# Decode compression: three rows from four products instead of two rows from three

## The edit

Sub-blocks are dealt into three classes, so that 255 outputs are 3 x 85, and three neighbouring outputs come from four products of 340 columns (four heads times 85). Three products with 340 columns go to one bank each; the fourth is cut in two halves of 170 columns, which share banks 1 and 2. VectorE forms four operands of 340 columns for each step instead of two of 512; two of these (`D2`, `D4`) are double-buffered by step, and the other two are written in place. The first product now takes `D2` and so waits for VectorE. Two derived weights (sum and difference) take the place of one. The hidden rows are three tiles of 340 columns. Their sums are joined by five VectorE operations instead of two, and ScalarE's three sigmoids stand in the first step of the next pass, where two stood before: one at the last product of the pass and one at the start of the next. The second layer runs for class 1, then for classes 0 and 2. The page table is loaded transposed, so that the row list can put sub-blocks in the order of the classes. Some tiles are laid over others, and the reload of four prompt rows comes in the last pass.

```diff
 def hgrn_phase
-            sp.dma_start(keep["pgp"][:], io["pages"].rearrange("o (c g) -> (o c) g", g=NPAGE)).then_inc(pgp_in, 16)
+            sp.dma_start(keep["pgp"][:], io["pages"].rearrange("o (c g) -> g (o c)", g=NPAGE),
+                         allow_slow_non_contiguous=True).then_inc(pgp_in, 16)
...
 def decode_output_phase, TensorE
             def product(s, n):
...
-                if n == 0:
-                    turned_in((s // 2, 1))
-                    if j == 0:
-                        need(pe, kept, m)
-                else:
-                    pe.wait_ge(diff_r, 2 * s + n)
-                    if j == 0:
-                        need(pe, added, 2 * m - 2 + n)
-                left = (ws[:, kind, j], w1[:, kind, j], w1[:, kind, NJ + j])[n]
-                right = (Or, D1, D2)[n][:, s % 4]
-                mm = nc.tensor.matmul(pH[n][:], left, right, start=(j == 0), stop=(j == NJ - 1))
...
+                if j == 0:
+                    if n == 0:
+                        need(pe, kept, m)
+                    else:
+                        need(pe, added, 5 * m - (2, 0)[n - 1] if m else 0)
+                own = lambda t: t.rearrange("p (h n) -> p h n", n=HT)
+                lo, hi = own(pH[n][:, 0:KVH * HT]), own(pH[n][:, KVH * HT:6 * HT])
+                if n == 0:
+                    pe.wait_ge(diff_r, 4 * s + 2)
+                    mm = nc.tensor.matmul(lo, wplus_of(kind, j), D2[:, s % 2], start=first, stop=last)
...
+                elif n == 1:
+                    pe.wait_ge(diff_r, 4 * s + 4)
+                    nc.tensor.matmul(lo, wminus_of(kind, j), x2[:, s % 4], start=first, stop=last,
+                                     skip_group_check=True)
+                    mm = nc.tensor.matmul(hi, w1[:, kind, NJ + j], D4[:, s % 2, 2:4], start=False, stop=last,
+                                          skip_group_check=True)
...
+                    nc.tensor.matmul(lo, w1[:, kind, j], x0[:, s % 4], start=first, stop=last, skip_group_check=True)
+                    nc.tensor.matmul(hi, w1[:, kind, NJ + j], D4[:, s % 2, 0:2], start=False, stop=last,
+                                     skip_group_check=True).then_inc(prod, 1)
...
 ScalarE
-                A(hs[1].rearrange("p a n -> p (a n)"), pH[0][:], ACT.Copy).then_inc(kept, 1)
+                A(hs[1], pH[0][:, 0:KVH * HT], ACT.Copy, scale=0.5).then_inc(kept, 1)
...
             def product(s, n):
                 m, j = divmod(s, NJ)
                 if (j, n) == (NJ - 1, 0):
                     keep_sum(m)
-                if (j, n) == (NJ - 1, 2):
-                    bend(m, 0)
-                if (j, n) == (0, 0) and m:
-                    bend(m - 1, 1)
+                if j == 0 and m:
+                    bend(m - 1, n)
...
 VectorE
             def differences(Q, n):
+                s = 2 * Q + n
                 if n == 0:
                     bank = place[Q, 3][0]
                     v.wait_ge(ev[bank], emptied[Q, 3][1])
-                    need(v, prod, 2 * Q - 2)
-                s = 2 * Q % 4 + n
-                V.tensor_tensor(D1[:, s], D2[:, s], Or[:, s], ALU.subtract).then_inc(diff_r, 1)
-                e, o = (t[:, s].rearrange("p (h n) -> p h n", h=KVH) for t in (D2, Or))
-                v.wait_ge(diff_r, 4 * Q + 2 * n + 1)
-                V.tensor_tensor(e[:, :, 0:HSUB - 1], e[:, :, 1:HSUB], o[:, :, 0:HSUB - 1],
-                                ALU.subtract).then_inc(diff_r, 1)
+                need(v, prod, s - 1)
+                a, b = s % 4, s % 2
+                V.tensor_tensor(D4[:, b], x1[:, a], x3[:, a], ALU.subtract).then_inc(diff_r, 1)
+                V.tensor_tensor(D2[:, b], x1[:, a], x2[:, a], ALU.add).then_inc(diff_r, 1)
+                v.wait_ge(diff_r, 4 * s + 1)
+                V.tensor_tensor(x0[:, a], x0[:, a], x2[:, a], ALU.subtract).then_inc(diff_r, 1)
+                v.wait_ge(diff_r, 4 * s + 3)
+                V.tensor_tensor(x2[:, a], x2[:, a], x1[:, a], ALU.subtract).then_inc(diff_r, 1)
...
-            def join_sum(m, par):
-                v.wait_ge(kept, m + 1)
-                if par == 0:
+            def join_sum(m, n):
+                wide, rest = pH[n][:, 0:KVH * HT], pH[n][:, KVH * HT:6 * HT]
+                if n == 1:
+                    v.wait_ge(kept, m + 1)
                     v.wait_ge(full[1], m + 1)
+                    V.scalar_tensor_tensor(hs[0], wide, 0.5, hs[1], ALU.mult, ALU.add).then_inc(added, 1)
+                    v.wait_ge(added, 5 * m + 1)
+                    V.scalar_tensor_tensor(hs[1], wide, -0.5, hs[1], ALU.mult, ALU.add).then_inc(added, 1)
+                    V.tensor_tensor(hs[2][:, 2 * HT:4 * HT], hs[0][:, 2 * HT:4 * HT], rest, ALU.subtract).then_inc(added, 1)
                 else:
                     v.wait_ge(prod, NJ * (m + 1))
-                need(v, k2, 2 * (m - 1) + par + 1)
-                V.tensor_tensor(hs[par].rearrange("p a n -> p (a n)"), pH[1 + par][:],
-                                hs[1].rearrange("p a n -> p (a n)"), ALU.add).then_inc(added, 1)
+                    V.tensor_tensor(hs[2][:, 0:2 * HT], hs[0][:, 0:2 * HT], rest, ALU.subtract).then_inc(added, 1)
+                    v.wait_ge(added, 5 * m + 4)
+                    V.tensor_tensor(hs[0], hs[0], wide, ALU.add).then_inc(added, 1)
```

More of the change, by code:

```diff
@@ L69 @@
 C_SUB = C_EPS + 2
-C_N = C_SUB + 1
+C_PAGE = C_SUB + 2
+C_N = C_PAGE + 256
 L_LEV, L_RST = 0, NLEV * 128
@@ L117, in _constants @@
         c[32 * q:32 * q + KVH * G, C_FOLD:C_FOLD + KVH * G] = np.eye(KVH * G)
-    c[:, C_SUB] = 4 * CD * (r % (PAGE // CD // 2))
+    order = np.concatenate([np.arange(n, NSUB, 3) for n in range(3)])
+    page, inside = order // (PAGE // CD), order % (PAGE // CD)
+    for n in range(2):
+        c[:, C_SUB + n] = 2 * CD * inside[n * P:(n + 1) * P]
+    c[page, C_PAGE + np.arange(NSUB)] = 1.0
     c[:, C_EPS] = RMS_EPS
@@ L1121, in page_rows @@
                 pe.wait_ge(pag_w, 1)
-                nc.tensor.transpose(pS[1][:, 1, 400:400 + NB], pagw.rearrange("p g s -> p (g s)"),
-                                    ident[0:NB, 0:NB]).then_inc(pag_t, 1)
+                for a in range(2):
+                    mm = nc.tensor.matmul(pS[1][:, 1, 400 + a * NB:400 + (a + 1) * NB],
+                                          const[0:NPAGE, C_PAGE + a * P:C_PAGE + (a + 1) * P], pagw,
+                                          start=True, stop=True)
+                mm.then_inc(pag_t, 1)
             def turn(s):
@@ L1576, in _ @@
             v.sem_inc(comb, 3)
-            V.tensor_copy(pagw, keep["pgp"][:].unsqueeze(2).to_broadcast(
-                [NB, NPAGE, P // NPAGE])).then_inc(pag_w, 1)
+            V.tensor_copy(pagw, keep["pgp"][:]).then_inc(pag_w, 1)
             def list_rows():
                 v.wait_ge(pag_t, 1)
-                V.tensor_scalar(pagf, pS[1][:, 1, 400:400 + NB], 2.0 * PAGE, const[:, C_SUB:C_SUB + 1],
-                                ALU.mult, ALU.add).then_inc(pag_f, 1)
-                v.wait_ge(pag_f, 1)
+                for a in range(2):
+                    V.tensor_scalar(pagf[:, a], pS[1][:, 1, 400 + a * NB:400 + (a + 1) * NB], 2.0 * PAGE,
+                                    const[:, C_SUB + a:C_SUB + a + 1], ALU.mult, ALU.add).then_inc(pag_f, 1)
+                v.wait_ge(pag_f, 2)
                 for a in range(2):
@@ L1587, in list_rows @@
                         row[:].rearrange("p (b a) r -> p a b r", a=2)[:, a],
-                        const[:, C_SLOT + a * CD:C_SLOT + (a + 1) * CD].unsqueeze(1).to_broadcast([P, NB, CD]),
-                        2.0, pagf.unsqueeze(2).to_broadcast([P, NB, CD]), ALU.mult, ALU.add)
+                        const[:, C_SLOT:C_SLOT + CD].unsqueeze(1).to_broadcast([P, NB, CD]),
+                        2.0, pagf[:, a].unsqueeze(2).to_broadcast([P, NB, CD]), ALU.mult, ALU.add)
                 ins.then_inc(row_r, 1)
@@ L1650, in decode_output_phase @@
     NT = NSEL // 2
-    HSUB = NSUB // 2
+    HT = NCMP // 3
     NJ, NSTEP = CD // 2, NB * CD
@@ L1666, in decode_output_phase @@
         big = sb("big", [P, 16, 512])
[L1667 to L1671, removed]
+        raw = big[:, 0:8].rearrange("p a n -> p (a n)").rearrange("p (s h n) -> p s h n", s=4, h=KVH)
+        x0, x1, x2, x3 = (raw[:, :, :, a:a + HT] for a in (0, HT + 1, 2 * HT + 1, 1))
+        rest = big[:, 8:16].rearrange("p a n -> p (a n)")
+        pairs_of = lambda a: rest[:, a:a + 2 * KVH * HT].rearrange("p (s h n) -> p s h n", s=2, h=KVH)
+        D2, D4 = pairs_of(0), pairs_of(2 * KVH * HT)
+        weights_of = lambda a: rest[:, a:a + NJ * 2 * DH].rearrange("p (j e) -> p j e", j=NJ)
+        early_of = lambda k: oT[:, k:k + 2, 0:SEQ].rearrange("p k (j e) -> p k j e", e=2 * DH)
+        wplus = early_of(HG + 2), weights_of(4 * KVH * HT)
+        wminus = early_of(HG + 4), weights_of(4 * KVH * HT + NJ * 2 * DH)
+        hs2 = sb("hs2", [P, 1024])
+        hs = [hs2[:, n * KVH * HT:(n + 1) * KVH * HT] for n in range(3)]
```

(90 more changed lines are left out.)

65 lines of the change are left out of this document (31 added, 34 removed).

## The program it belongs to

```python
def compress(rows, w1, w2, pe):
    n_sub = T // CMP_D              # 4096 / 16 = 256
    n_cmp = n_sub - CMP_R + 1       # 255, CMP_R = 2
    sub = rows[:, :n_sub * CMP_D].reshape(B, n_sub, CMP_D, NSA_KV_HEADS, NSA_DH)
    proj = jnp.einsum('bnjhd,rjde->rbnhe', sub, w1.reshape(CMP_R, CMP_D, NSA_DH, CMP_HID))
    h = jnp.einsum('jd,jde->e', pe, w1)
    for r in range(CMP_R):
        h = h + proj[r, :, r:r + n_cmp]
    return jnp.einsum('bnhe,ed->bnhd', jax.nn.silu(h), w2)
```

## Where the time went without the edit

| | before |
|---|---|
| median of 3 runs (lowest, highest) | 2073.42 us (2067.58, 2084.3) |
| profiled execution, its span | 2075.76 us, 2073.9 us |
| TensorE matmul busy | 1896.2 us (91%) |
| TensorE weight load busy | 1279.3 us (62%) |
| VectorE busy | 1115.0 us (54%) |
| ScalarE busy | 731.9 us (35%) |
| GpSimd busy | 564.9 us (27%) |
| mean granted TensorE clock | 0.956 |

### One profiled run, no edit

The page is one execution under the profiler, slowest core; times in us unless marked ns, Lnnn a source line. Parts: engine busy times, 40 slices in busy tenths (PEclk is TensorE's granted clock), DMA queues, the critical chain, the costliest instruction groups (busy, mean ns, idle before and its releaser), DMA issues. The chain is left out here.

```text
span 2073.9 us, 25285 instructions
## 1 busy us (share of the span) xinstructions
PE 1896.2 (91%) x8967; PEld 1279.3 (62%) x8967; DVE 1115.0 (54%) x2051; ACT 731.9 (35%) x1387; POOL 564.9 (27%) x585
## 2 busy tenths in 40 slices
PE   8999999999999999999758688798888888999997
PEld 7888888888888877777534344343444444444433
DVE  4677787777733455666533335445353444521476
ACT  0232133332100033333326456565555565610112
POOL 0000000000020044444635554654656565030000
PEclk9999999999999999999969899899998998999998
DMA  6223233123233211120344353736465563573222
GB/s 243 102 75 118 72 118 118 63 100 101 80 129 122 104 46 47 47 87 13 106 141 127 105 161 94 222 106 190 131 181 154 163 188 121 190 274 150 81 82 82
DMA packets 79801, 250.55 MB, mean 121 GB/s; under 512 B 12132, under 2 KB 36016, under 8 KB 66384
## 3 DMA queue, kind: packets, MB, share of 16 engines
q1 hardware_dynamic: 49624, 149.62, 20.3%
q0 software_dynamic: 28800, 95.45, 15.3%
q10 hardware_dynamic: 1280, 4.23, 0.6%
HBM read 224.92 MB, written 24.33 MB: 120 GB/s over the span
## 5 line engine op out<-in xcount | busy, mean ns | idle before, releaser
L2347 ACT ACTIVATE big<-dtb 64x512 f32<-64x512 f32 x512 | 302.4, 591 | 219.0 <-remote 122.7
L2045 PE MATMUL dpH<-big,w 128*128 128x512 f32 x512 | 282.5, 646 | 3.8 <-DVE hs L2508 2.2
L2489 DVE TENSOR_TENSOR big<-big 128x512 f32<-128x512 f32 x128 | 88.0, 687 | 226.7 <-ACT big L2347 133.2
L1359 POOL MEMSET kbd<- 128x128 f32 x1 | 0.2, 204 | 603.6 <-POOLq L145 603.6
L2020 PEld LDWEIGHTS dtb<-const,Xr 128*128 128x128 f32 x512 | 68.6, 155 | 153.0 <-issue 102.3
L1384 POOL TENSOR_SCALAR oT<-oT,rd 128x128 f32<-128x128 f32 (+3 forms) x116 | 122.0, 1066 | 143.3 <-DVE rd L1495 143.3
L1978 POOL DMA_INDIRECT KV<-d_cache,gi x104 | 107.3, 1032 | 185.4 <-DVE gi L2612 135.9
L2045 PE MATMUL dpH<-big 128*128 128x512 f32 x256 | 148.1, 662 | 6.2 <-issue 6.1
L2020 PE MATMUL dtb<-const,Xr 128*128 128x128 f32 x512 | 89.7, 304 | 67.8 <-ACT big L2347 56.2
L1958 POOL DMA_INDIRECT Xr<-d_cache,row x120 | 123.6, 1030 | 74.8 <-issue 33.4
L1958 POOL DMA_INDIRECT xT<-d_cache,row x112 | 109.3, 976 | 119.0 <-PE dtb L2020 77.2
(11 more groups left out here) (416 smaller groups left out, 3668.0 us busy)
## 6 DMA issues: line engine op xcount, KB each, us to landing
w<-d_w_in SPq DMA_DIRECT2D x30, 1024.0 KB, 6.7
strips<-d_w_in SPq DMA_DIRECT2D x30, 1024.0 KB, 6.9
d_win_sample<-Wt SPq DMA_DIRECT2D x8, 1024.0 KB
xT<-d_w_out SPq DMA_DIRECT2D x8, 1024.0 KB, 8.1
Xr<-d_w_out SPq DMA_DIRECT2D x8, 1024.0 KB
Wt<-d_win SPq DMA_DIRECT2D x8, 896.0 KB
oT<-d_cache SPq DMA_DIRECT2D x84, 80.0 KB
xT<-d_xT SPq DMA_DIRECT2D x8, 520.0 KB, 8.4
```

The costliest lines, as they stand in the source:

```text
L2045: mm = nc.tensor.matmul(pH[n][:], left, right, start=(j == 0), stop=(j == NJ - 1))
L2347: ins = A(dst[:, :, :, hd], tb[bank][hd * DH:(hd + 1) * DH].rearrange("p (j h n) -> p j h n", j=2, h=2), ACT.Copy)
L2489: V.tensor_tensor(D1[:, s], D2[:, s], Or[:, s], ALU.subtract).then_inc(diff_r, 1)
```

## Expected

It took no decode engine as full, TensorE as nearest to a bound. Columns -34, third class +8, VectorE +10, passes even and clock -5 gave about -21 us: 2052 us, range 2015 to 2085.

## Measured

New time over old: 1.0226, so slower.

The kernel before took 2073.87 us (median of 10 runs, 2066.01 to 2084.3) and the changed kernel 2122.05 us (10 runs, 2110.45 to 2136.36). The ratio is 1.0226, with a 95% interval of 1.0194 to 1.0259. The change makes the kernel slower by about 48 us.

What follows compares the result with a forecast made beforehand.

Steps and rivals of the forecast that it cites:

- TensorE's columns: Decode products on TensorE: a step falls from 1536 to 1360 columns, about 0.32 us; 41 us over 128 steps, counted as 34.
- passes' ends: At pass ends three sigmoids of 0.5 us replace two of 721 ns, and the 1283 ns table load moves later; taken as even.
- Second layer and mix: Work added on TensorE: a third class in the second layer and the mix, about 1 us a batch row, 8 in all.
- the two more matmuls that the forecast names: Two more short matmuls in each decode step, each with its own weights, for which the column saving is counted as 34 us.
- VectorE, +10 us: Four operations a step take 2.0 us against 1.4 for two, over 80 us; a step in hand hides most, 10 charged.
- an old wait for the sum: The wait for the sum at the place where the table load stood beside a pass's last product; forecast to go, no separate size.
- The strongest way to slower: Table load and sigmoids delay evictions 2 us more at 16 pass ends, VectorE adds 0.3 us a step; about 2098 us.
- Clock, -5 us: Lower idle was to keep the granted clock up, worth some 5 us.

## Afterwards

### Why the prediction was wrong

The forecast was 2052 us, faster, from a sum of -34 us for TensorE's columns, +8 for the third class, +10 for VectorE, nothing for the passes' ends and -5 for the clock. The kernel became slower by 48 us (ratio 1.0226, 1.0194 to 1.0259).

The main cause that the runs show is the third class of the values' second layer: eight more short matmuls a batch row, in the time in which GpSimd gathers the chosen cache rows. Left out of the changed kernel, they gave back 0.85 of the 2.26 points, about 18 us (ratio 1.0141, 1.0102 to 1.0179). With as many put alone into the kernel before, it lost 1.15 points, about 24 us (1.0115, 1.0085 to 1.0146). So they are some 40 to 50% of the loss from either side. The rest is not shown by a run; the traces put it at the pass ends.

- **Second layer and mix, about 1 us a row, 8 us in all.** This is the term that was mis-sized most clearly. The price fits short matmuls that run freely, eight in 0.5 to 0.75 us. In their place sixteen took 6.6 to 7.5 us in five of eight rows. From the operation that makes the gather's index, the next 8 us and more run normally; from 11 to 19 us TensorE starts only about 17 matmuls, in the kernel before as well as after (26 in the 3 us ahead of that, before). The second layer alone therefore cost some 18 to 24 us.
- **TensorE's columns, -34 us over 128 steps.** The size of one step was right: 0.29 us where nothing waits, against 0.32 forecast. The step that failed is to count it in nearly every step. The saving comes out only where TensorE's queue ends the wait: 2.3 us a row, in the last six steps, about 18 us for eight rows. Each row also holds a window of 19.1 us, from the index operation to the first copy of the gathered rows, which the saved columns did not shorten: it was 19.08 us before and 19.09 after. A step's products went from six matmul instructions to ten, as each of the two more matmuls that the forecast names is two instructions.
- **VectorE, +10 us.** Its operations took 511 ns, as estimated (503). TensorE's wait for them ahead of a step's first product was 9.6 us in the decode stage. With two of the four operations left out that wait fell to 0.2 us, but the kernel was as slow (1.0228, 1.0185 to 1.0271), so it cost nothing that could be measured.
- **Passes' ends, taken as even.** They were not: the traces show 2.4 us a row more at the key pass's end, and 2.1 us between the next row's first product and its index operation. What is new there and stands in the trace is the work that joins four products into three rows, five operations on VectorE instead of two. TensorE waited 17.9 us for them ahead of a pass's second product, and 2.2 us before the change; and from the first of them to the index operation VectorE had eleven operations to do instead of six, 4.5 to 4.7 us instead of 3.4 to 3.8. The forecast prices sigmoids and the table load here and lets an old wait for the sum go, but it has no price for these operations. No run took them away, so what they cost stays open.
- **The strongest way to slower, 2098 us.** Its terms do not add up to that time: 16 times 2 us and 128 times 0.3 us on top of 2052 are about 2122 us, or 2112 if the 10 us for VectorE are not counted twice. That the first is the time measured is luck, for it gives the pass ends to the table load and the sigmoids and 0.3 us a step to VectorE, and neither was borne out: putting the first sigmoid back into the old pass, with the third class moved to the earlier group, left the kernel at 1.0264 (1.0235 to 1.0293).
- **Clock, -5 us.** It went the other way: the mean granted clock was 0.948 after and 0.956 before. Where TensorE trickles, the clock falls behind it: 0.67 in the 6.8 us after one such lull.

What stays open: the window's lull itself, which is in the kernel before too. Cutting the gathered bytes to under a quarter did not shorten the window, so bytes do not set it. In the traces TensorE's signals come late while GpSimd issues gathers and hardly ever at other times, but that the issuing is the cause was not isolated. About 1.1 to 1.4 of the 2.26 points (the pass ends by the traces) were not isolated by a run either.

### What to carry to other kernels

A saving counts only in the steps where that engine's own queue ends the wait, so count those steps in the trace before multiplying by all of them, and take out any window that the saving does not shorten. Price added instructions by what the same instructions take in the very slot where they will stand, not where they run freely: here eight more short matmuls were 0.5 us in one place and some 4 us in another. Moving them to the earlier place did not help, as other matmuls then stood in the slow one (ratio 1.0264 with the sigmoid moved too). So count all that has to pass through a slow stretch, and price every operation that a change adds at the end of a pass, where another engine waits for it.

### What the runs showed of the hardware that was not expected

- In the last 8 of the 19 us between a row's index and the first copy of its gathered rows, TensorE starts about one matmul in 0.47 us, and ScalarE and VectorE wait for TensorE's signals (semaphores). In the changed kernel one came 9.2 us behind the recorded end of its last matmul (1485.29 for 1476.05 us), and three more within 0.3 us of it. The ends of matmuls are modelled, so the trace does not tell whether the matmul or only its signal was late.
- Late signals and gathers go together. In the kernel before, between 1140 and 1700 us, 54% of 120 signals of TensorE that ended a wait came over 1 us behind the recorded end of their instruction while GpSimd issued gathers one behind the other, and none of 22 did at other times.
- The supply of instructions does not show as the cause. In the kernel before, TensorE was in such a lull from 1464.6 to 1471.3 us, and in the stretch from 1464 to 1471.5 us no packet of the instruction queues ran. The Trainium skill ("Runtime: NRT & Kernel Launch", section "Instruction fetch mechanics") says that instructions are refilled in blocks of 16 KiB and that the cost of passing from one block to the next is mostly hidden; this trace agrees as far as the lull came without such a packet.
- Gathers of 16 partitions instead of 128, as many as before, moved 22.39 MB instead of 95.45 in a whole run, and the copy behind them did not start sooner: 19.0 to 21.3 us behind the index instead of 19.1.
